# Mixture-of-experts units of 32 tokens instead of 64, on four column strips of TensorE instead of two

### Which function is being tuned?

```python
D_MODEL = 1024; SEQ = 256; CTX_LEN = 256; DEPTH = 2
N_EXPERTS = 16; TOP_K = 2; D_FF_EXPERT = 512

def moe_ffn(h, w_router, router_bias, w1, w3, w2):
    """w1/w3 (E, D, F); w2 (E, F, D). Router shared across layers."""
    ...
    gate = jnp.sum(jax.nn.one_hot(idx, N_EXPERTS, dtype=jnp.float32) * wts[..., None], axis=1)
    out = jnp.zeros(h.shape, jnp.float32)
    for e in range(N_EXPERTS):
        a = jax.nn.silu(h @ w1[e]) * (h @ w3[e])
        out = out + gate[:, e:e + 1] * (a @ w2[e]).astype(jnp.float32)
    return out.astype(h.dtype)
```

### What was edited?

`U` goes from 64 to 32 and `ROUNDS` from 24 to 40. `up` takes w1 and w3 together: four strips of 32 columns, two for the column halves of w1 and two for those of w3, in one PSUM bank that alternates with the half. `down` gives four column quarters of 256. The silu now works on the lower 64 partitions and the product on the upper 64, where w3's result lies; the lower 64 of `act_e` are set to zero once in each layer. The acts' transpose for unit u moves to the middle of `up` of unit u+1. Loads and stores of a unit become four of 32 rows and 256 columns. The filling of `pass_in` and `pass_out` shrinks from 24 to 20 transfers of 512 KB each.

```diff
-U = P // 2
+U = P // 4
 PAIRS = E // 2
-ROUNDS = 24
+ROUNDS = 40
...
             for rows in (pass_in, pass_out):
-                for n in range(ROUNDS):
+                for n in range(2 * U * ROUNDS // P):
                     sp.dma_start(rows[P * n:P * n + P, :], filler).then_inc(pass_filled, 16)
...
-                for k in range(2):
-                    pool.dma_start(xs[U * k:U * k + U, half, :], pass_in[rows, 512 * k:512 * k + 512]).then_inc(xs_in[half], 16)
+                for k in range(4):
+                    pool.dma_start(xs[U * k:U * k + U, half, :], pass_in[rows, 256 * k:256 * k + 256]).then_inc(xs_in[half], 16)
...
-                def silu_out(v):
-                    act.wait_ge(w1_summed, v + 1)
+                def silu_out(v, half):
+                    act.wait_ge(up_summed, v + 1)
                     act.wait_ge(gated, v + 1)
-                    act.activation(silu_e[:, :], bank[2][:, 0:256], ACT.Silu).then_inc(silu_ready, 1)
+                    act.activation(silu_e[2 * U:P, :], bank[2 + half][0:2 * U, 0:256], ACT.Silu).then_inc(silu_ready, 1)
...
                 def ye_out(u, r, half):
                     act.wait_ge(down_summed, 1 + u + 1)
-                    act.wait_ge(ye_stored, u * 32 + 1)
-                    act.activation(ye[:, :], bank[4][:, :], ACT.Copy).then_inc(ye_copied, 1)
+                    act.wait_ge(ye_stored, u * 64 + 1)
+                    act.activation(ye[:, :], bank[4][:, 0:256], ACT.Copy).then_inc(ye_copied, 1)
                     act.wait_ge(ye_copied, 1 + u + 1)
                     rows = rows_of(act, r, half, first)
-                    for k in range(2):
-                        act.dma_start(pass_out[rows, 512 * k:512 * k + 512], ye[U * k:U * k + U, :]).then_inc(ye_stored, 16)
+                    for k in range(4):
+                        act.dma_start(pass_out[rows, 256 * k:256 * k + 256], ye[U * k:U * k + U, :]).then_inc(ye_stored, 16)
...
                 with act.Fori(first, last) as r:
                     for half in range(2):
                         u = 2 * r + half
-                        silu_out(u + 1)
                         acts_out(u)
+                        silu_out(u + 1, 1 - half)
                         he_out(u + 2)
                         ye_out(u, r, half)
...
-                        dve.tensor_tensor(act_e[:, :], silu_e[:, :], bank[3][:, 0:256], ALU.mult).then_inc(gated, 1)
+                        dve.tensor_tensor(act_e[2 * U:P, :], silu_e[2 * U:P, :], bank[2 + half][2 * U:P, 0:256], ALU.mult).then_inc(gated, 1)
...
-                def up(what, half, p16, done):
-
-                    w = weights(what, half, p16)
+                def up(half, p16, u):
+
+                    ws = [weights(what, half, p16) for what in range(2)]
                     for k in range(J):
-                        for s in range(2):
+                        if k == J // 2 and u is not None:
+                            turn_acts(u)
+                        for s in range(4):
                             o = U * s
-                            mm = pe.matmul(bank[2 + what][o:o + U, 0:256], he[:, k % 4, U * (k // 4):U * (k // 4) + U],
-                                           w[:, k, 256 * s:256 * s + 256], start=(k == 0), stop=(k == J - 1))
-                    mm.then_inc(done, 1)
+                            mm = pe.matmul(bank[2 + half][o:o + U, 0:256], he[:, k % 2, U * (k // 2):U * (k // 2) + U],
+                                           ws[s // 2][:, k, 256 * (s % 2):256 * (s % 2) + 256], start=(k == 0), stop=(k == J - 1))
+                    mm.then_inc(up_summed, 1)
...
                     for f in range(FT):
-                        for s in range(2):
+                        for s in range(4):
                             o = U * s
-                            mm = pe.matmul(bank[4][o:o + U, :], acts[:, f % 2, U * (f // 2):U * (f // 2) + U],
-                                           w[:, f, 512 * s:512 * s + 512], start=(f == 0), stop=(f == FT - 1))
+                            mm = pe.matmul(bank[4][o:o + U, 0:256], acts[:, f % 2, U * (f // 2):U * (f // 2) + U],
+                                           w[:, f, 256 * s:256 * s + 256], start=(f == 0), stop=(f == FT - 1))
                     mm.then_inc(down_summed, 1)
...
                     for half in range(2):
                         u = 2 * r + half
                         pe.wait_ge(he_copied, u + 2)
-                        pe.wait_ge(silu_ready, u + 1)
-                        up(0, 1 - half, p16s[half], w1_summed)
-                        turn_acts(u)
-                        up(1, 1 - half, p16s[half], up_summed)
+                        up(1 - half, p16s[half], u)
                         turn(u + 2, r + 1, half)
                         down(u, half, p16s[0])
```

More of the change, by code:

```diff
@@ L106, in hybrid_block @@
         gbias = sb("gbias", [H_A, 4, 2])
-        ends = sb("ends", [H_A, 4, 2, C])
         cols = sb("cols", [P, 10 * 32])
@@ L133, in hybrid_block @@
         modrows = [rstd[0:34, 256 * b:256 * b + 256] for b in range(2)]
+        ends = modv[0:H_A, 1, 0:2, :, :].rearrange("h s w j -> h (s w j)").rearrange("h (k d c) -> h k d c", k=4, d=2)
         modvs = modv[:, :, :, :, :].rearrange("p l v w j -> p (l v) w j")
@@ L213, in hybrid_block @@
         back = (h_row, uT[:, :, :].rearrange("p a b -> p (a b)").rearrange("p (c n) -> p c n", c=C))
-        he = area(0, 4, P)
-        xs = area(2048, 2, 512)
+        he = area(0, 2, P)
+        xs = area(2048, 2, 256)
         act_e = area(5120, 256)
-        acts = area(5376, 2, P)
+        acts = area(5376, 2, 2 * U)
         silu_e = area(5632, 256)
-        ye = area(6144, 512)
+        ye = area(6144, 256)
         table = area(8440, ROUNDS)
@@ L244, in hybrid_block @@
         ids_f = area(10800, ROUNDS, PAIRS)
-        over = area(10170, E, 8)
+        over = area(11120, E, 16)
         half_at = area(10300, 2)
@@ L386, in hybrid_block @@
         he_copied = sem("he_copied")
-        w1_summed = sem("w1_summed")
         acts_turned = sem("acts_turned")
@@ L458, in slot_free @@
                 eng.wait_ge(out_summed, 8 * layer + 8)
-        pass_in = nc.dram_tensor("pass_in", [P * ROUNDS, D], F32, kind="Internal").ap()
-        pass_out = nc.dram_tensor("pass_out", [P * ROUNDS, D], F32, kind="Internal").ap()
+        pass_in = nc.dram_tensor("pass_in", [2 * U * ROUNDS, D], F32, kind="Internal").ap()
+        pass_out = nc.dram_tensor("pass_out", [2 * U * ROUNDS, D], F32, kind="Internal").ap()
         lower_dram = nc.dram_tensor("lower_dram", [H_A, P, 2, C, P], F32, kind="Internal").ap()
@@ L673, in experts @@
                         if layer == 0 and (half, what) == (0, 2):
-                            sp.wait_ge(xs_in[1], 32)
+                            sp.wait_ge(xs_in[1], 64)
                         slot_free(sp, last_slot - RING + 1 + 3 * half + what)
@@ L829, in experts @@
                 pool.wait_ge(rows_chosen, 2 * layer + 2)
-                pool.wait_ge(pass_filled, 16 * 2 * ROUNDS)
+                pool.wait_ge(pass_filled, 16 * 2 * (2 * U * ROUNDS // P))
                 for ch in range(c0, C):
@@ L845, in experts @@
                         load_unit(r + 1, half, first)
-                pool.wait_ge(ye_stored, last * 64 + 65)
+                pool.wait_ge(ye_stored, last * 128 + 129)
                 pool.tensor_tensor(small[:, 46:47], epsv[:, :], epsv[:, :], ALU.mult)
@@ L1262, in he_out @@
                     act.wait_ge(xs_turned, v + 1)
-                    act.activation(he[:, :, :], bank[0][:, :].rearrange("p (j e) -> p j e", e=P), ACT.Copy).then_inc(he_copied, 1)
-                def silu_out(v):
-                    act.wait_ge(w1_summed, v + 1)
+                    act.activation(he[:, :, :], bank[0][:, 0:2 * P].rearrange("p (j e) -> p j e", e=P), ACT.Copy).then_inc(he_copied, 1)
+                def silu_out(v, half):
+                    act.wait_ge(up_summed, v + 1)
                     act.wait_ge(gated, v + 1)
-                    act.activation(silu_e[:, :], bank[2][:, 0:256], ACT.Silu).then_inc(silu_ready, 1)
+                    act.activation(silu_e[2 * U:P, :], bank[2 + half][0:2 * U, 0:256], ACT.Silu).then_inc(silu_ready, 1)
                 def acts_out(u):
                     act.wait_ge(acts_turned, u + 1)
-                    act.activation(acts[:, :, :], bank[1][:, 0:256].rearrange("p (t e) -> p t e", e=P), ACT.Copy).then_inc(
+                    act.activation(acts[:, :, :], bank[1][:, 0:2 * P].rearrange("p (t e) -> p t e", e=P)[:, :, 2 * U:P], ACT.Copy).then_inc(
                         acts_copied, 1)
@@ L1286, in experts @@
                 he_out(2 * first)
-                silu_out(2 * first)
+                silu_out(2 * first, 0)
                 he_out(2 * first + 1)
@@ L1296, in experts @@
                 u = 2 * last
-                silu_out(u + 1)
                 for half in range(2):
                     acts_out(u + half)
+                    if half == 0:
```

(31 more changed lines are left out.)

### What does the profiler show before the change?

One profiled execution on the slowest core, in us unless ns is written; L12 is line 12 of the kernel. 1 busy time (PEld: TensorE's weight loads), 2 busy tenths in 40 slices (PEclk: granted clock), 3 DMA queues, 4 the chain that ended last, 5 costly groups with the idle time before them and its releaser, 6 DMA issues. The chain is left out here.

```text
span 1772.1 us, 21654 instructions
## 1 busy us (share of the span) xinstructions
PE 1509.6 (85%) x8203; PEld 868.0 (49%) x8204; DVE 496.7 (28%) x1235; ACT 393.6 (22%) x744; POOL 246.0 (14%) x436
## 2 busy tenths in 40 slices
PE   7999998899898599978886699999988677878994
PEld 3444545666573345434443345556667543434542
DVE  2464676533413000000000414445654300000001
ACT  4324303334214111111111411111211311111113
POOL 4011061000000200000001002223432010000000
PEclk9999999999999899998998799999998888898997
DMA  9991343376822877799882810042030269999642
GB/s 353 410 382 51 123 139 104 108 257 229 283 98 110 300 283 270 256 395 392 329 320 61 326 64 0 1 170 116 1 110 33 105 240 388 402 395 407 235 184 83
DMA packets 118588, 377.10 MB, mean 213 GB/s; under 512 B 27175, under 2 KB 27331, under 8 KB 110331
## 3 DMA queue, kind: packets, MB, share of 16 engines
q1 hardware_dynamic: 99520, 337.07, 50.6%
q0 software_dynamic: 8160, 24.76, 4.1%
q10 hardware_dynamic: 10843, 14.41, 2.6%
HBM read 326.74 MB, written 49.32 MB: 212 GB/s over the span
## 5 line engine op out<-in xcount | busy, mean ns | idle before, releaser
L2522 PE MATMUL bank<-ring,work 128*64 128x256 f32 x2944 | 374.0, 412 | 96.6 <-DMA ring<-in_w 94.4
L2522 PEld LDWEIGHTS bank<-ring,work 128*64 128x64 f32 x2944 | 222.3, 149 | 251.1 <-DMA ring<-in_w 119.2
L1844 DVE TENSOR_TENSOR work<-work,bank 128x256 f32<-128x256 f32 x46 | 19.4, 421 | 670.9 <-PE bank L2522 670.9
L2541 PE MATMUL bank<-ring,work 128*64 128x512 f32 x736 | 168.0, 599 | 4.4 <-ACT work L1272 4.4
L2354 PE MATMUL bank<-uT,ring 128*128 128x512 f32 (+1 forms) x384 | 148.6, 524 | 0.0
L2068 PE MATMUL bank<-uT,ring 128*128 128x512 f32 x320 | 141.4, 601 | 0.0
L819 POOL DMA_DIRECT2D work<-pass_in x92 | 48.2, 525 | 550.9 <-PE bank L2513 537.0
L2068 PEld LDWEIGHTS bank<-uT,ring 128*128 128x128 f32 x320 | 61.2, 193 | 75.3 <-issue 75.3
L2541 PEld LDWEIGHTS bank<-ring,work 128*64 128x64 f32 x736 | 49.4, 137 | 90.6 <-issue 90.3
L2354 PEld LDWEIGHTS bank<-uT,ring 128*128 128x128 f32 x384 | 69.2, 192 | 45.8 <-issue 43.5
L2357 PE MATMUL bank<-ring,uT 128*128 128x512 f32 x192 | 87.6, 603 | 4.7 <-ACT uT L943 4.7
(11 more groups left out here) (357 smaller groups left out, 1607.7 us busy)
## 6 DMA issues: line engine op xcount, KB each, us to landing
ring<-in_w SPq DMA_DIRECT2D x96, 2048.0 KB, 14.7
ring<-in_w_mod SPq DMA_DIRECT2D x24, 2048.0 KB, 9.6
ring<-in_c_w_in SPq DMA_DIRECT2D x10, 2048.0 KB, 11.6
ring<-in_ab_w_in SPq DMA_DIRECT2D x8, 2048.0 KB, 16.3
pass_in<-level SPq DMA_DIRECT2D x24, 512.0 KB, 13.5
pass_out<-level SPq DMA_DIRECT2D x24, 512.0 KB, 13.0
work<-pass_in POOLq DMA_DIRECT2D x92, 128.0 KB, 7.1
pass_out<-work ACTq DMA_DIRECT2D x92, 128.0 KB, 7.3
```

Source lines behind the costliest of these rows:

```text
L2522: mm = pe.matmul(bank[2 + what][o:o + U, 0:256], he[:, k % 4, U * (k // 4):U * (k // 4) + U], w[:, k, 256 * s:256 * s + 256], start=(k == ...
L2541: mm = pe.matmul(bank[4][o:o + U, :], acts[:, f % 2, U * (f // 2):U * (f // 2) + U], w[:, f, 512 * s:512 * s + 512], start=(f == 0), stop= ...
```

### How fast was the old version?

| what | value |
|---|---|
| time, median of 3 | 1772.96 us (1772.61 to 1775.64) |
| the profiled execution: time / span | 1773.79 us / 1772.1 us |
| mean granted TensorE clock | 0.938 of full speed |
| TensorE busy (matmul) | 1509.6 us, 85% of the span |
| `up` matmuls (L2522) | 374.0 us busy, 2944 instructions, 64 for a unit |
| `down` matmuls (L2541) | 168.0 us busy, 736 instructions, 16 for a unit |
| TensorE idle ahead of `up`, ended by weights landing | 94.4 us |
| matmuls of the experts, first layer | 592.5 to 960.4 us of the span |
| matmuls of the experts, second layer | up to 1735.2 us of the span |
| units in both layers | 46, so 23 rounds |

### What was predicted before the run?

Experts were taken as bound in turn by TensorE and by the arrival of weights, hardly overlapping. The terms 38 + 13 - 14 + 10 - 5 = +42 us gave 1815 us, with a range of 1780 to 1860 us.

### Did it help?

Slower: a run takes 3.6% more time than it did.

The kernel with the change takes 1834.78 us (median of 4 runs, 1833.25 to 1839.6), the kernel before 1773.4 us beside it: a ratio of 1.0355, 95% interval 1.0325 to 1.0385. It is slower by 61.4 us. The profiled execution took 1839.6 us with a span of 1837.7 us, 65.6 us more than the span of before.

The account below looks back on a forecast made before the run.

Parts of the forecast that it names:

- That a pair takes some 21 us for the weights plus its rounds: Experts' stages: a pair takes 21 us for the weights plus 2R'-1 units, R' being its rounds after the change.
- The pairs that go from one round to two: Experts: 40 us against 34.6, +5.4 us each for some seven pairs, 38 us, weights' slots being held through a second round.
- the unit: Experts: the change halves a unit's streaming, not its transposes; estimated at 6.3 us, against 11.6 us for 64 tokens.
- Four rounds instead of two: Experts: a pair of four rounds takes 65 us, +13 us for about one pair.
- Three instead of two: Experts: a pair of three rounds takes 52.5 us against 51.7 us for two before, nearly nothing.
- The last pairs: End of each layer's experts: the last pair has no load behind it and wins some 7 us, twice, -14 us.
- the stores: Experts' output: stores need 7.3 us to land, longer than the new unit; with one `ye` buffer copies wait, perhaps +10 us.
- the filling: Early in the kernel, before the experts: less filling saves perhaps 5 us.
- The rounds: Experts of both layers: most rounds are doubled or nearly so within the new room of 40; 38 taken.
- The other side: Most one-round pairs stay, two-round pairs take three, ends and filling win 20 us: 1755 us; chance of faster 0.13.

### Why the prediction held

The forecast was 1815 us, slower by 42 us, with a range of 1780 to 1860; measured were 1834.78 us, slower by 61.4 us.

**The main cause.** The experts' weights are loaded into slots that come free only in a pair's last round, and loading them takes the same time for small and large units. Halving the matmul work of a unit could gain little in the pairs of one round, which were already at the weights' pace (34.6 us a pair with the DMA engines busy throughout; 31.8 us after). And units of 32 tokens need 36 rounds where units of 64 needed 23, and every further round of a pair holds its slots for 11 to 14 us more while the loads rest: in the changed kernel pairs of one, two, three and four rounds took 31.8, 42.6, 55.9 and 70.3 us, with the DMA engines busy for all, 83%, 66% and 55% of that time. With the small units held to 23 rounds (tokens 33 to 64 of each unit of 64 left out) the span was 1675.8 us, 96.3 us below the kernel before; the 13 further rounds cost 157.4 us in the experts' stages, 12.1 us each. With an eighth of the weights loaded in both kernels the changed one was 45.5 us faster, 1598.1 against 1643.6 us, all of it in the second layer, so it is in waiting for the loads, not in the units, that the time is lost. In the first layer the rounds went from 13 to 22, and with the thin loads the two kernels took the same there (312.6 and 313.8 us).

**That a pair takes some 21 us for the weights plus its rounds: held.** After, in a pair of two rounds, the last `down` of the pair's first expert ended at 818.3 us, and w1 and w3 of the next pair's second expert let TensorE go at 839.47 us: 21.1 us, as before.

**The pairs that go from one round to two: right in kind, the price of each too small.** Forecast were seven pairs at +5.4 us. There were five, four of which lost 8.0 to 8.8 us, and the fifth, at the start of the second layer, 2.4 us: 35.8 us against the 38 forecast. That these sums agree is luck, fewer pairs at a higher price each. The term that was mis-sized is the unit. It was put at 6.3 us. At full speed it takes 6.2 us within a round and 7.1 us where the loop goes to the next one (0.76 us of idle time there), about 13.3 us a round; and the first units behind a wait are slower, since TensorE had stood still.

**Four rounds instead of two: +13 forecast, +18.0 measured**, for the same reason, over seven units. **Three instead of two: nearly nothing forecast, +2.8 to +4.3 us each measured**, 15.0 us in four pairs.

**The last pairs: wrong in sign.** A gain of 7 us in each layer was forecast, since no load stands behind them. Whole pairs compared, four units of 11.6 us do take some 9 us longer than six of 6.3. But the pair is still bound by its own weights until those of its second unit have landed, and by then the `up` of one of the four large units is over and the next is half done. What is left of the pair took 35.3 and 36.5 us before and 38.8 and 39.5 us after: a loss of 6.5 us in place of a gain of 14. This is the step of the sum that failed, and at 20.5 us its largest miss. The others add up to only some 3 us, because they go in both directions: the stores (10 us too high), the pairs that kept one round (9.8 us) and the seven pairs (2 us) on one side, the pairs that took three (15 us) and four rounds (5 us) and the filling (5 us) on the other. So the total was nearer than its terms, and part of that is luck.

**The rounds: 38 taken, 36 measured.** Four pairs kept one round, and they gained 9.8 us together, which the forecast had left out. This went the other way.

**The stores (+10 us) and the filling (-5 us): neither was there.** With a second output buffer the kernel took 1838.67 us, no less than without, although the 75.8 us for which the copy had waited for stores in the first layer's experts were gone. A store needed 4.9 us to land (7.3 before), and the waits for it had stood beside waits for weights. The first experts began at 592.5 us with 24 filling transfers to each tensor and with 20.

**What the forecast did not name:** a merged `up` needs w1 and w3 together. Put alone into the kernel before, this wait made it 36 us slower (1809.09 against 1773.26 us). The forecast's count of 21 us plus whole units has it in it without saying so: by that count the kernel before would take 21 + 3 x 11.6 = 55.8 us for a pair of two rounds. It took 51.7 us, since it worked on w1 while w3 was on its way, and 57.9 us with the joint wait. What the joint wait costs in units of 32 was not measured.

**The other side** was a time of 1755 us if most one-round pairs kept one round and the two-round pairs took three. Four of nine kept it and six of seven took three, and it was still slower. The four won only 9.8 us; the other five lost 35.8 us; three rounds cost 3 to 4 us more than two and not less; and the ends and the filling won nothing.

### What carries over to other kernels?

Before making the compute of a tile cheaper, ask per stretch which of the two, loads or engine, sets its pace, and what lets the next load start. Where a buffer is freed by the last use, more and smaller passes over it hold it longer, and the saved compute comes back as waiting. Count the passes from the data: here half a unit was 1.57 times as many rounds, and rounds, not tokens, were what was paid. Two operands that are used in one pass are waited for together; where they land one after the other, the first had been work to fill the gap.

### What did the runs show of the hardware?

Four column strips of 32 kept up with the streaming: both matrices took 3.86 us (64 instructions), where two strips of 64 took 3.62 to 3.67 us for each matrix (32 instructions). So the weights went through TensorE 1.9 times as fast, for half as many tokens. The Trainium skill (TensorE: Matmul & The Clock Gate, Part 3: Packing small matmuls — row/col tiling) says that matmuls on separate tiles of the array run concurrently; the trace agrees.

TensorE's clock fell when it had waited for weights. Windows of the changed kernel (length, busy times, granted clock, DMA share, GB/s): the work ahead of a wait, the wait, then from the landing on over the next wait, then a full-speed round.

```profile
809.20:818.40 9.20, 8.39 (x134) 4.18 (x132) 0.85 (x2) 2.01 (x6) 2.98 (x7) 1.00 0.91 333
818.40:823.50 5.10, 0.00 (x1) 0.03 (x2) 0.00 (x0) 0.00 (x0) 0.99 (x2) 0.87 1.00 394
823.50:839.50 16.00, 9.02 (x104) 4.11 (x105) 0.42 (x1) 1.80 (x5) 1.99 (x4) 0.71 1.02 410
```

```profile
847.20:860.80 13.60, 12.83 (x207) 6.43 (x196) 0.85 (x2) 2.84 (x8) 3.96 (x9) 1.00 0.69 249
```

After the wait of 5.15 us the first 32 instructions took 3.64 us, the next 2.58 us, and at full clock 1.93 us: half of `up` ran at about the lower of the two levels (1.2 of 2.4 GHz), and the granted clock of that stretch was 0.71. Against the same kernels with an eighth of the weights loaded, the matmuls of `up` were busy for 54 us more in the changed kernel and for 32.5 us more in the kernel before. The difference of 21.5 us is a fifth of the 111 us by which full loads cost the changed kernel more. The Trainium skill (the same page, HAM oscillation — how this bites in real kernels) describes a matmul kernel whose short runs of matmuls between waits for DMA start cold each time; the trace agrees, with 3.64 us after the wait for what takes 1.93 us at full clock.

The small transfers did not slow the weights. In a pair of one round all traffic together came to 393 GB/s before, over 34.62 us with the DMA engines busy throughout, with two loads and two stores of 128 KB a unit. With four of each of 32 KB it came to 413 GB/s, in the changed kernel with its small units held to 23 rounds:

```profile
743.00:774.95 31.95, 17.25 (x200) 7.83 (x201) 0.85 (x2) 2.84 (x8) 3.97 (x8) 0.71 1.02 413
```

Each round's start that followed on full-speed work cost TensorE 0.71 to 0.84 us of idle time that no engine or transfer ended. With units of 64, of 11.6 us, no such gap stood in the timeline. What part of the loop it is was not tried.
